# Six pieces of the conditioning product shared out anew: GpSimd takes the first quarter of the rows, VectorE the second and third, TensorE the fourth

## Chip, core and metric

The kernel runs on one core of one Trainium2 chip, as one program. A core has TensorE (PE, matrix products), VectorE (DVE), ScalarE (ACT), GpSimd (POOL) and SyncE (SP), which here only issues transfers. The metric is the device time of one launch in microseconds (us); less is better. The time before is 1813.45 us, the median of three runs that lie between 1813.28 and 1813.73 us.

## What is computed

The program is a two-layer network for 512 tokens of width 2048. In each layer a condition vector `c` gives shift, scale and gate by one product with a wide matrix (adaLN); the input is normalised, scaled and shifted with them, goes through a mixer, and is added back with the gate.

```python
cond = jax.nn.silu(c)                                   # 1 x 2048
for layer in range(2):
    mod = cond @ ada_w[layer] + ada_b[layer]            # 2048 x 6144 matrix, fp32
    shift, scale, gate = jnp.split(mod[:, None, :], 3, axis=-1)
    h = rms_norm(x, norm_w[layer]) * (1.0 + scale) + shift
    y = even_mixer(h, ...) if layer % 2 == 0 else odd_mixer(h, ...)
    x = x + gate * y
return rms_norm(x, final_norm_w)
```

The mixers begin with projections `h @ w_in`. Only the shift and scale of the first layer matter for the change: nothing of the first projection can run before they are there, so their 2048 x 4096 part of `ada_w` (32 MiB, `ada_first`) is streamed in at the very start of the program.

## The kernel before

**Columns and rows.** The 4096 columns of shift and scale are cut into eight blocks e = 0 to 7, each with the 256 shift and the 256 scale columns that two of the sixteen 128-row tiles of `h` need. Blocks 1 to 7 are one piece each, block 0 is two half pieces, so there are nine pieces, `PIECES`, numbered 0 to 8. The 2048 rows of a piece come as four quarters q = 0 to 3 of 1 MiB, each with four row tiles j of 128 rows by 512 columns. Quarter q always lands in the same buffer, `ada_q[q]`: `ada_t`, `x_in0`, `x_in1`, `ada_x`. There is one buffer per quarter, so a quarter of the next piece can only be fetched when that of this piece is used up.

**Who multiplies.** `UNITS[n]` names the quarters of piece n that TensorE takes; VectorE takes those before them. Pieces 0 to 2 are TensorE's alone. In the six pieces 3 to 8 TensorE takes q = 2 and 3 (`ada_products`, L699: four products with a 128x1 stationary column of `silu_c` and 512 moving columns), and VectorE takes q = 0 and 1 (`early_ada`, L1723: eight operations on 128x512 that scale a row tile by a column of `silu_c` and add it up, in `ada_acc` for even blocks and `ada_row` for odd ones). Each of the eight waits for the one before it.

**How a piece is finished.** VectorE adds TensorE's partial rows from PSUM bank `GW` to its own sum (L1796), TensorE adds the 128 partitions up and turns the result into columns (`ada_columns`, L709), VectorE makes `mod` and `modA` of them (L1799, L1801), ScalarE scales and shifts two tiles of `h` and rounds them to `mov_hi` (`affine`, L1290), and VectorE forms the remainder `mov_lo` (`split_lo0`, L1702). Then TensorE can multiply these two tiles with the early weights of seven output blocks (`early(e, part)`, L717, 42 products of 512 columns for each e), whose fp32 weights are split in two by ScalarE (`early_hi`) and VectorE (`early_lo`, L1760, one operation on 128x1792).

**What sets the order.** Everything is written out by hand, each engine has its own fixed list, and semaphores join them. VectorE's list in one piece n is: norm of two tiles (L1700), `early_lo`, the addition L1796, `mod` and `modA`, `early_ada(n+1, 0)`, two `split_lo0`, `early_ada(n+1, 1)`. TensorE's is: the products of the piece with `early(e-1, 1)` behind them, the columns, `early(e-1, 2)`, `early(e-1, 3)`, `early(e, 0)`. SyncE issues all transfers from one list: q = 1 of a piece, the early weights of the block, q = 2, q = 3, and then q = 0 of the next piece (L542 to L552). Each waits until its buffer is free, and whatever stands behind it in the list waits too. GpSimd does nothing before its ten operations at the very end.

After piece 8 TensorE works off the last early products and goes on with the first layer's projections (L688 to L690).

Of the kernel before, what the change touches and what calls it, by code (L numbers as in the profile page):

```python
# [23 lines left out]
NH0 = 8  # L24
# [6 lines left out]
UNITS = [range(0 if e < 2 else 2, 4) for e, _ in PIECES]  # L31
P_USED = [sum(len(u) for u in UNITS[:n]) for n in range(len(PIECES) + 1)]
D_USED = [sum(u[0] for u in UNITS[:n]) for n in range(len(PIECES) + 1)]
# [7 lines left out]
SLOTS = 8  # L41
# [54 lines left out]
def build(nc, t, debug=None):  # L96
    ctx = ExitStack()
    with ctx:
# [154 lines left out]
        zero_ok = sem("zero_ok")  # L253
# [9 lines left out]
        ade_used = sem("ade_used")  # L263
        ada_p_used = sem("ada_p_used")
# [93 lines left out]
        half0_ok = sem("half0_ok")  # L358
# [49 lines left out]
        EW = 2 * NB_E * P  # L408

# [100 lines left out]
        def _(sp):  # L510
# [12 lines left out]
            def first_ada(n, q):  # L523

                (e, h), before = PIECES[n], LAST_PIECE.get(PIECES[n][0] - 1, -1)
                if e > 0 and q in UNITS[before]:
                    sp.wait_ge(ada_p_used, P_USED[before] + UNITS[before].index(q) + 1)
                elif e > 0:
                    sp.wait_ge(ade_used, D_USED[before] + q + 1)
                c = slice(0, 2048) if h is None else slice(h * 1024, h * 1024 + 1024)  # L530
                sp.dma_start(ada_q[q][:, c], ada_first[4 * e + q][:, c]).then_inc(in_piece(n, q)[0], 16)
# [22 lines left out]
            sp.dma_start(sums[:], t["consts2"]).then_inc(in_const, 16)  # L554
            sp.dma_start(const[:], t["consts0"]).then_inc(in_const, 16)
# [112 lines left out]
        def _(pe):  # L668
# [65 lines left out]
            pe.wait_ge(zero_ok, 1)  # L734
# [306 lines left out]
            def head(h, before=None):  # L1041
# [10 lines left out]
                for s in range(NC0 * SLOTS):  # L1052
# [3 lines left out]
                    if p is not None:  # L1056
                        n = AT0[h, 0] + p // SLOTS
                        proj_slot(n, 0, 0, p % SLOTS, bank_out(n) if p % SLOTS == 0 else None,
                                  done=half0_ok if h == NH0 - 1 and s == 8 * SLOTS - 5 else None)
# [195 lines left out]
        def _(act):  # L1255
# [222 lines left out]
            def head(h, before=None):  # L1478
# [9 lines left out]
                for s in range(NC0 * SLOTS):  # L1488
# [5 lines left out]
                    if h == NH0 - 1 and s == 8 * SLOTS - 2:  # L1494
                        act.wait_ge(half0_ok, 1)
                        split_y(0)
                        split_y(1)
# [95 lines left out]
            def group(g, before=None):  # L1593
                st = merged(group_stages(g), group_stages(before) if before is not None else {})
                for s in range(8 * SLOTS):
                    if s % SLOTS == 0 and s > 0:
                        (z1_tanh if s // SLOTS % 2 == 0 else q1_copy)(g, (s // SLOTS - 1) // 2)
                    if g == NG1 - 1 and s == 8 * SLOTS - 3:
                        act.wait_ge(half_ok, 1)
# [54 lines left out]
        def _(dve):  # L1654
# [12 lines left out]
            V.memset(ada_row[:], 0.0).then_inc(zero_ok, 1)  # L1667
# [55 lines left out]
            def early_ada(n, q):  # L1723

                e, acc = PIECES[n][0], ada_acc_of(PIECES[n][0])[:, piece_cols(n)]
                if q == 0:
                    dve.wait_ge(silu_c_ok, 1)
                    wait(dve, ada_col, LAST_PIECE.get(e - 2, -1) + 1)
                else:
                    dve.wait_ge(ade_used, D_USED[n] + q)  # L1730
                dve.wait_ge(*in_piece(n, q))
                for j in range(4):
                    w, c = piece_w(n, q, j), silu_c[:, 4 * q + j:4 * q + j + 1]
                    if j == 0 and q == 0:
                        step(V.tensor_scalar(acc, w, c, None, ALU.mult))
                    else:
                        ins = V.scalar_tensor_tensor(out=acc, in0=w, scalar=c, in1=acc, op0=ALU.mult, op1=ALU.add)
# [45 lines left out]
            for n, (e, h) in enumerate(PIECES):  # L1783
# [23 lines left out]
                if n + 1 < len(PIECES) and UNITS[n + 1][0] > 0:  # L1807
                    early_ada(n + 1, 0)
                for k in ks:
                    split_lo0(k)  # L1810
                if n + 1 < len(PIECES) and UNITS[n + 1][0] > 1:
                    early_ada(n + 1, 1)
# [551 lines left out]
        def _(pool):  # L2364
            pool.wait_ge(fsc_ok, N_POOL)
# [70 lines left out]
```

## Time and profile before

| | us |
|---|---|
| median of 3 runs (lowest, highest) | 1813.45 (1813.28, 1813.73) |
| the profiled execution | 1812.83 |
| its span on the core | 1811.0 |
| TensorE busy / VectorE busy | 1771.9 / 1200.8 |
| ScalarE busy / GpSimd busy | 668.9 / 7.2 |
| columns of the last piece start on TensorE | 121.98 |

All times of the trace count from the start of the span. The profiled execution took 1.8 us more than its span and 0.6 us less than the median. Busy time is the time in which an engine's instructions run; a matmul's end is modelled, so a TensorE busy 98% isn't at its peak 98% of the time. "Granted clock" is the share of TensorE's full clock (2.4 GHz) that it was given in a stretch; 0.50 is the lower level of 1.2 GHz. GpSimd's durations are rough, so the spacing of its instructions is used where there are several.

### The profile page before, as it was taken

The page shows a single profiled execution, that of the slowest core. Times are in us where ns is not written, and L with a number is a line of the kernel's source. Part 1 is how long each engine was busy: PE and PEld are TensorE (multiplying, and loading weights), DVE is VectorE, ACT ScalarE, POOL GpSimd, SP SyncE. Part 2 cuts the span into 40 slices and gives each one's busy share as a digit, 9 for nine tenths or more (in the row PEclk, how much of TensorE's full clock was granted, in tenths as well). Part 3 has the DMA queues.
Part 4 walks back from the last instruction along what each step waited for, and adds up shares of the span by engine and source line. Part 5 has one row for each costly group of instructions (what it writes and reads, how often), then busy time and mean ns, then how long its engine had stood idle before and what let it go on. Part 6 is the DMA issues. An engine that isn't in the chain of part 4 may idle for free.

```text
span 1811.0 us, 28156 instructions
## 1 busy us (share of the span) xinstructions
PE 1771.9 (98%) x11346; PEld 1402.0 (77%) x11346; DVE 1200.8 (66%) x2357; ACT 668.9 (37%) x1467; POOL 7.2 (0%) x14
## 2 busy tenths in 40 slices
PE   7999999999999999999998999899999999999997
PEld 3668777777777777777776788688888888888887
DVE  4866677676858676775757766747777777784333
ACT  4335243343434352433425322423332333353221
POOL 0000000000000000000000000000000000000001
PEclk9999999999999999999999999999999999999999
DMA  9983333342323433233232866343324333324332
GB/s 381 405 321 114 123 116 112 119 144 105 121 107 117 146 105 123 105 111 140 105 117 88 284 232 236 128 146 130 121 105 146 108 135 113 140 82 149 120 116 105
DMA packets 56080, 268.12 MB, mean 148 GB/s; under 512 B 6280, under 2 KB 7944, under 8 KB 35728
## 3 DMA queue, kind: packets, MB, share of 16 engines
q1 hardware_dynamic: 55952, 266.33, 41.0%
q8 instruction: 90, 1.47, 0.3%
q14 instruction: 38, 0.31, 0.0%
HBM read 257.38 MB, written 8.93 MB: 147 GB/s over the span
## 4 chain that ended last, share of the span: by engine, by line
PE 93%; DMA 3%; DVE 2%; SPq 1%; ACT 0%; issue 0%; DVEq 0%
PE psum L688 26%; PE psum L690 24%; PE psum L689 24%; DMA ada_x<-in_ada_first 2%; PE psum L1161 1%; PE psum L1135 1%; PE psum L727 1%; PE psum L965 1%; PE psum L728 1%; PE psum L729 1%; PE psum L983 1%; PE psum L705 1%; PE psum L1146 1%; PE psum L850 1%; PE psum L974 1%; DMA ada_t<-in_ada_late 1%
## 5 line engine op out<-in xcount | busy, mean ns | idle before, releaser
L688 PE MATMUL psum<-mov_hi,w_hi 128*128 128x512 f32 x1984 | 804.7, 406 | 6.5 <-DVE mov_lo L1718 4.7
L690 PE MATMUL psum<-mov_hi,w_lo 128*128 128x512 f32 x1984 | 775.5, 391 | 0.0
L689 PE MATMUL psum<-mov_lo,w_hi 128*128 128x512 f32 x1984 | 774.6, 390 | 0.0
L688 PEld LDWEIGHTS psum<-mov_hi,w_hi 128*128 128x128 f32 x1984 | 373.4, 188 | 108.1 <-issue 31.0
L690 PEld LDWEIGHTS psum<-mov_hi,w_lo 128*128 128x128 f32 x1984 | 373.0, 188 | 81.0
L689 PEld LDWEIGHTS psum<-mov_lo,w_hi 128*128 128x128 f32 x1984 | 373.9, 188 | 67.7
L1663 DVE TENSOR_TENSOR w_lo<-w_raw,w_hi 128x512 fp32r<-128x512 f32 x504 | 336.4, 685 | 96.7 <-ACT w_hi L1268 96.0
L1268 ACT ACTIVATE w_hi<-w_raw 128x512 fp32r<-128x512 f32 x504 | 291.1, 621 | 4.7 <-PE psum L690 4.2
L1679 DVE SCALAR_TENSOR_TENSOR ada_acc<-ada_t,silu_c,ada_acc 128x512 f32<-128x512 f32 x240 | 178.7, 745 | 11.9 <-DMA ada_t<-in_ada_late 4.7
L1538 ACT ACTIVATE osq<-res 128x512 f32<-128x512 f32 x28 | 17.7, 632 | 212.3 <-DVE res L2183 212.3
L1582 ACT ACTIVATE pr<-pr,st 128x128 f32<-128x128 f32 x128 | 49.7, 390 | 118.2 <-DVE st L2262 118.2
L1577 ACT ACTIVATE q<-psum 128x512 f32<-128x512 f32 x16 | 9.6, 597 | 150.3 <-PE psum L690 150.3
L2183 DVE SCALAR_TENSOR_TENSOR res<-psum,mod,ada_t 128x512 f32<-128x512 f32 x14 | 10.5, 750 | 69.9 <-PE psum L690 69.9
L2236 DVE SCALAR_TENSOR_TENSOR both<-dist,const,psum 128x512 f32<-128x512 f32 x64 | 44.9, 743 | 14.2 <-PE psum L1135 12.5
L2254 DVE TENSOR_TENSOR prT<-psum,dist 128x512 f32<-128x512 f32 x64 | 41.1, 684 | 14.2 <-PE psum L1146 14.2
L727 PE MATMUL psum<-mov_hi,w_hi 128*128 128x512 f32 x112 | 46.1, 411 | 3.9 <-DVE mov_lo L1705 3.9
L1414 ACT ACTIVATE pa<-pa,stat 128x128 f32<-128x128 f32 (+3 forms) x60 | 33.1, 552 | 36.6 <-DVE stat L2049 36.6
L2276 DVE SCALAR_TENSOR_TENSOR res<-psum,res 128x512 f32<-128x512 f32 x16 | 11.1, 692 | 53.4 <-PE psum L1161 53.4
L1420 ACT ACTIVATE AT<-psum 128x128 f32<-128x128 f32 (+3 forms) x32 | 14.0, 437 | 86.6 <-PE psum L974 86.6
L1384 ACT ACTIVATE XX<-psum 128x128 f32<-128x128 f32 x16 | 4.4, 278 | 110.8 <-PE psum L850 110.8
L728 PE MATMUL psum<-mov_lo,w_hi 128*128 128x512 f32 x112 | 44.3, 396 | 0.0
L729 PE MATMUL psum<-mov_hi,w_lo 128*128 128x512 f32 x112 | 44.1, 394 | 0.0
(347 smaller groups left out, 1751.0 us busy)
## 6 DMA issues: line engine op xcount, KB each, us to landing
w_raw<-in_w_pack SPq DMA_DIRECT2D x126, 1024.0 KB, 4.9
ada_t<-in_ada_late SPq DMA_DIRECT2D x128, 512.0 KB, 5.7
x_in<-in_ada_first SPq DMA_DIRECT2D x14, 1024.0 KB, 9.3
w_raw<-in_w_early SPq DMA_DIRECT2D x8, 896.0 KB, 9.8
ada_t<-in_ada_first SPq DMA_DIRECT2D x7, 1024.0 KB, 7.9
ada_x<-in_ada_first SPq DMA_DIRECT2D x7, 1024.0 KB, 11.5
res<-in_x_t SPq DMA_DIRECT2D x4, 1024.0 KB, 8.3
xr<-in_x_t SPq DMA_DIRECT2D x16, 256.0 KB, 4.1
```

The source lines that it names most:

```text
L688: mm(PJ[r], w_hi[r][:, ks], mov_hi[:, kt], start=(j == 0), stop=False)
L689: mm(PJ[r], w_hi[r][:, ks], mov_lo[:, kt], start=False, stop=False)
L690: ins = mm(PJ[r], w_lo[r][:, ks], mov_hi[:, kt], start=False, stop=(j == KC - 1))
L727: mm(EARLY[b], w_hi[e % 2][:, ks], mov_hi[:, kt], start=(k == 0), stop=False)
L728: mm(EARLY[b], w_hi[e % 2][:, ks], mov_lo[:, kt], start=False, stop=False)
L729: ins = mm(EARLY[b], w_lo[e % 2][:, ks], mov_hi[:, kt], start=False, stop=(k == KC - 1))
L1268: f(w_hi[r][:, c], w_raw[r][:, c], ACT.Copy).then_inc(w_hi_ok, 1)
L1582: f(pr[u % 2][:, n * P:n * P + P], pr[u % 2][:, n * P:n * P + P], ACT.Exp, scale=-1.0, bias=st1[u % 2][:, n:n + 1], accum_out=st1[u % 2][: ...
L1663: V.tensor_tensor(w_lo[r][:, c], w_raw[r][:, c], w_hi[r][:, c].bitcast(F32), ALU.subtract)\
L1679: ins = V.scalar_tensor_tensor(out=ada_acc[:], in0=w, scalar=c, in1=ada_acc[:], op0=ALU.mult, op1=ALU.add)
L2236: V.scalar_tensor_tensor(out=both[r][:], in0=dist1[:, hf * 512:hf * 512 + 512], scalar=con("slope1")[:, g * GH + 2 * w + r:g * GH + 2 * w ...
L2254: ins = V.tensor_tensor(tile4(prT[u % 2][:, j * T:j * T + T]), tile4((TR, OA)[u % 2]), part, ALU.mult)
```

## The change

- `UNITS` gives TensorE only the last quarter, q = 3, of pieces 3 to 8.
- VectorE takes q = 1 in the place in its list where it took q = 0, and q = 2 where it took q = 1. The sum now starts with q = 1. The first operation of q = 2 takes `pool_sum` as its addend, not its own sum.
- GpSimd takes q = 0. For each piece it makes four products into `pool_sum` or `pool_tmp` and adds three of them up, then adds VectorE's sum of q = 1 to it (eight operations on 128x512). It begins when q = 0 has landed and VectorE is through with q = 2 of the piece before, since that reads `pool_sum`.
- `pool_sum` and `pool_tmp` lie in the space of the constants `const`, whose transfer therefore waits for VectorE's last q = 2.
- SyncE issues q = 0 of the next piece when GpSimd's fourth product of this one is done, q = 1 and q = 2 when VectorE is through with them.
- TensorE's very first matmul, which clears bank `GW`, waits for `silu_c` instead of for a memset of its own; two semaphores of layer code are merged into one that counts further. Neither changes an order.

```diff
-UNITS = [range(0 if e < 2 else 2, 4) for e, _ in PIECES]
+UNITS = [range(0 if e < 2 else 3, 4) for e, _ in PIECES]
 P_USED = [sum(len(u) for u in UNITS[:n]) for n in range(len(PIECES) + 1)]
-D_USED = [sum(u[0] for u in UNITS[:n]) for n in range(len(PIECES) + 1)]
+G_USED = [sum(u[0] > 0 for u in UNITS[:n]) for n in range(len(PIECES) + 1)]
+D_USED = [sum(u[0] for u in UNITS[:n]) - G_USED[n] for n in range(len(PIECES) + 1)]
...
+        pool_sum, pool_tmp = const[:, 0:ADA_W], const[:, ADA_W:2 * ADA_W]
...
                 elif e > 0:
-                    sp.wait_ge(ade_used, D_USED[before] + q + 1)
+                    if q == 0:
+                        wait(sp, pool_used, G_USED[before + 1])
+                    else:
+                        sp.wait_ge(ade_used, D_USED[before] + q)
...
+            sp.wait_ge(ade_used, D_USED[-1])
             sp.dma_start(const[:], t["consts0"]).then_inc(in_const, 16)
...
-                if q == 0:
+                if q == 1:
                     dve.wait_ge(silu_c_ok, 1)
                     wait(dve, ada_col, LAST_PIECE.get(e - 2, -1) + 1)
                 else:
-                    dve.wait_ge(ade_used, D_USED[n] + q)
+                    dve.wait_ge(pool_acc, G_USED[n + 1])
...
-                    if j == 0 and q == 0:
+                    if j == 0 and q == 1:
                         step(V.tensor_scalar(acc, w, c, None, ALU.mult))
                     else:
-                        ins = V.scalar_tensor_tensor(out=acc, in0=w, scalar=c, in1=acc, op0=ALU.mult, op1=ALU.add)
+                        before = pool_sum if j == 0 else acc
+                        ins = V.scalar_tensor_tensor(out=acc, in0=w, scalar=c, in1=before, op0=ALU.mult, op1=ALU.add)
...
                 if n + 1 < len(PIECES) and UNITS[n + 1][0] > 0:
-                    early_ada(n + 1, 0)
+                    early_ada(n + 1, 1)
                 for k in ks:
                     split_lo0(k)
                 if n + 1 < len(PIECES) and UNITS[n + 1][0] > 1:
-                    early_ada(n + 1, 1)
+                    early_ada(n + 1, 2)
...
+            step = Chain(pool, g_step)
+
+            def early_ada(n):
+
+                acc = (ada_acc, ada_row)[PIECES[n][0] % 2][:]
+                pool.wait_ge(*in_piece(n, 0))
+                wait(pool, ade_used, D_USED[n])
+                for j in range(4):
+                    w, c = piece_w(n, 0, j), silu_c[:, j:j + 1]
+                    ins = nc.gpsimd.tensor_scalar(pool_tmp if j > 0 else pool_sum, w, c, None, ALU.mult)
+                    if j == 3:
+                        ins.then_inc(pool_used, 1)
+                        pool.wait_ge(pool_used, G_USED[n + 1])
+                    else:
+                        step(ins)
+                    if j > 0:
+                        step(nc.gpsimd.tensor_tensor(pool_sum, pool_sum, pool_tmp, ALU.add))
+                pool.wait_ge(ade_used, D_USED[n] + 1)
+                nc.gpsimd.tensor_tensor(pool_sum, pool_sum, acc, ALU.add).then_inc(pool_acc, 1)
+
+            pool.wait_ge(silu_c_ok, 1)
+            for n in range(len(PIECES)):
+                if UNITS[n][0] > 0:
+                    early_ada(n)
```

GpSimd's list, which before begins with the ten operations of the end, now has this for piece 3, and the same for pieces 4 to 8. A name in brackets is the semaphore that the instruction waits on: `in_ada_p0` is the landing of q = 0, `ade_used` counts VectorE's finished quarters, `g_step` is GpSimd's own last operation.

```order
L2383 TENSOR_SCALAR const<-ada_t,silu_c 128x512 [waits in_ada_p0,silu_c_ok]
L2383 TENSOR_SCALAR const<-ada_t,silu_c 128x512 [waits g_step]
L2390 TENSOR_TENSOR const<-const 128x512 [waits g_step]
L2383 TENSOR_SCALAR const<-ada_t,silu_c 128x512 [waits g_step]
L2390 TENSOR_TENSOR const<-const 128x512 [waits g_step]
L2383 TENSOR_SCALAR const<-ada_t,silu_c 128x512 [waits g_step]
L2390 TENSOR_TENSOR const<-const 128x512 [waits pool_used]
L2392 TENSOR_TENSOR const<-const,ada_acc 128x512 [waits ade_used,g_step]
```

The last of the eight waits for VectorE's q = 1 (`ade_used`), and VectorE's q = 2 waits for it.

VectorE's list from the first quarter of piece 3 to the addition that closes the piece, before:

```order
L1735 TENSOR_SCALAR ada_acc<-ada_t,silu_c 128x512 [waits in_ada_p0,ada_col,silu_c_ok]
L1737 SCALAR_TENSOR_TENSOR ada_acc<-ada_t,silu_c,ada_acc 128x512 [waits v_step] x3
L1705 TENSOR_TENSOR mov_lo<-sq,mov_hi 128x512 [waits hi_ok] x2
L1737 SCALAR_TENSOR_TENSOR ada_acc<-x_in,silu_c,ada_acc 128x512 [waits in_ada_p1,ade_used]
L1737 SCALAR_TENSOR_TENSOR ada_acc<-x_in,silu_c,ada_acc 128x512 [waits v_step] x3
L1700 TENSOR_TENSOR hh<-res,rstd 128x512 [waits lo_ok] x2
L1763 TENSOR_TENSOR w_lo<-w_raw,w_hi 128x1792 [waits whe_ok]
L1796 TENSOR_TENSOR ada_acc<-psum,ada_acc 128x512 [waits ade_used,ada_p_used]
```

And now:

```order
L1743 TENSOR_SCALAR ada_acc<-x_in,silu_c 128x512 [waits in_ada_p1,ada_col,silu_c_ok]
L1746 SCALAR_TENSOR_TENSOR ada_acc<-x_in,silu_c,ada_acc 128x512 [waits v_step] x3
L1713 TENSOR_TENSOR mov_lo<-sq,mov_hi 128x512 [waits hi_ok] x2
L1746 SCALAR_TENSOR_TENSOR ada_acc<-x_in,silu_c,const 128x512 [waits in_ada_p2,pool_acc]
L1746 SCALAR_TENSOR_TENSOR ada_acc<-x_in,silu_c,ada_acc 128x512 [waits v_step] x3
L1708 TENSOR_TENSOR hh<-res,rstd 128x512 [waits lo_ok] x2
L1772 TENSOR_TENSOR w_lo<-w_raw,w_hi 128x1792 [waits whe_ok]
L1805 TENSOR_TENSOR ada_acc<-psum,ada_acc 128x512 [waits ade_used,ada_p_used]
```

VectorE has as many operations as before, in the same places; each quarter that it waits for is the next later one in the order of the transfers, and its second quarter also waits for GpSimd.

SyncE's list for one piece of the six, before:

```order
L531 DMA ada_t<-in_ada_first 128x2048 [waits ade_used]
L531 DMA x_in<-in_ada_first 128x2048 [waits ade_used]
L536 DMA w_raw<-in_w_early 128x1792 [waits wle_ok]
L531 DMA x_in<-in_ada_first 128x2048 [waits ada_p_used]
L531 DMA ada_x<-in_ada_first 128x2048 [waits ada_p_used]
```

And now:

```order
L538 DMA ada_t<-in_ada_first 128x2048 [waits pool_used]
L538 DMA x_in<-in_ada_first 128x2048 [waits ade_used]
L543 DMA w_raw<-in_w_early 128x1792 [waits wle_ok]
L538 DMA x_in<-in_ada_first 128x2048 [waits ade_used]
L538 DMA ada_x<-in_ada_first 128x2048 [waits ada_p_used]
```

The order of the transfers is the same; `ada_t` now waits for GpSimd, and the second `x_in` for VectorE instead of TensorE.

## Rows read from the trace of the kernel before

**Rows 1.** The page: busy time and instructions; TensorE's busy tenths in 40 slices.
```profile
PE 1771.9 (98%) x11346; PEld 1402.0 (77%) x11346; DVE 1200.8 (66%) x2357; ACT 668.9 (37%) x1467; POOL 7.2 (0%) x14
...
PE   7999999999999999999998999899999999999997
```

**Rows 2.** Busy time by stretch: us, busy (instructions) by engine, granted clock, DMA share, GB/s.
```profile
56.70:69.20 12.50, 12.50 (x70) 9.00 (x68) 10.88 (x17) 4.49 (x5) 0.00 (x0) 1.00 0.99 394
```

**Rows 3.** Timeline of VectorE, one piece: start, us, instruction, idle before it.
```profile
67.98 0.68 DVE L1796 TENSOR_TENSOR ada_row<-psum,ada_row 128x512 f32<-128x512 f32 x1
70.04 0.16 DVE L1799 TENSOR_TENSOR mod<-psum,params 128x4 f32<-128x4 f32 x1 [1.38 <-PE psum L714]
...
70.35 0.48 DVE L1735 TENSOR_SCALAR ada_acc<-ada_t,silu_c 128x512 f32<-128x512 f32 x1
...
70.87 2.33 DVE L1737 SCALAR_TENSOR_TENSOR ada_acc<-ada_t,silu_c,ada_acc 128x512 f32<-128x512 f32 x3
73.11 1.29 DVE L1705 TENSOR_TENSOR mov_lo<-sq,mov_hi 128x512 fp32r<-128x512 f32 x2
74.32 3.11 DVE L1737 SCALAR_TENSOR_TENSOR ada_acc<-x_in,silu_c,ada_acc 128x512 f32<-128x512 f32 x4
77.34 1.29 DVE L1700 TENSOR_TENSOR hh<-res,rstd 128x512 f32<-128x512 f32 x2
78.55 2.02 DVE L1763 TENSOR_TENSOR w_lo<-w_raw,w_hi 128x1792 fp32r<-128x1792 f32 x1
80.48 0.68 DVE L1796 TENSOR_TENSOR ada_acc<-psum,ada_acc 128x512 f32<-128x512 f32 x1
```

**Rows 4.** The chain that ended last: start, us, what; products and columns, pieces 3 to 8.
```profile
56.71 0.79 PE psum L714 x8
65.09 1.83 PE psum L705 x16
...
79.48 11.67 DMA ada_x<-in_ada_first
```

**Rows 5.** Timeline, end of the last piece: TensorE's columns wait for VectorE.
```profile
121.24 0.69 DVE L1796 TENSOR_TENSOR ada_row<-psum,ada_row 128x512 f32<-128x512 f32 x1 [1.31 <-PE psum L705]
123.08 0.16 DVE L1799 TENSOR_TENSOR mod<-psum,params 128x4 f32<-128x4 f32 x1 [1.14 <-PE psum L714]
...
121.98 1.05 PE L714 MATMUL psum<-ones,ada_row 128*128 128x1 f32 x8 [0.81 <-DVE ada_row L1796]
```

**Rows 6.** Piece 3's transfers: SyncE's timeline, then KB each and us to landing.
```profile
34.47 0.33 SPq L531 DMA_DIRECT2D ada_t<-in_ada_first  x1
35.33 0.33 SPq L531 DMA_DIRECT2D x_in<-in_ada_first  x1
41.33 0.33 SPq L531 DMA_DIRECT2D x_in<-in_ada_first  x1
...
ada_t<-in_ada_first SPq DMA_DIRECT2D x1, 1024.0 KB, 9.2
...
x_in<-in_ada_first SPq DMA_DIRECT2D x1, 1024.0 KB, 10.8
...
x_in<-in_ada_first SPq DMA_DIRECT2D x1, 1024.0 KB, 9.5
```

**Rows 7.** TensorE around its longest idle stretch: timeline, then stretches as in rows 2.
```profile
48.09 0.77 PE L727 MATMUL psum<-mov_hi,w_hi 128*128 128x512 f32 x1 [3.94 <-DVE mov_lo L1705]
...
48.00:51.00 3.00, 2.91 (x7) 2.37 (x8) 2.89 (x5) 1.70 (x1) 0.00 (x0) 0.50 0.99 412
51.00:54.00 3.00, 3.00 (x22) 1.20 (x21) 3.00 (x4) 0.00 (x0) 0.00 (x0) 0.93 1.02 418
```

**Rows 8.** GpSimd's two operations, and VectorE's beside it (ns least/median/most; first and last start).
```profile
0.24 0.10 POOL L2425 MEMSET const-float32-0.0<- 128x1 f32 x1 [0.24 <-issue]
...
1792.03 3.54 POOL L2369 TENSOR_TENSOR out_t<-res,rs 128x256 f32<-128x256 f32 x5 [1791.58 <-ACT rs L1650]
...
L2358 DVE SCALAR_TENSOR_TENSOR out_t<-res,params,psum x22: 476/476/483, 1791.6 to 1806.7; 128x256 f32<-128x256 f32 x22
```

More of the change, by code:

```diff
@@ L252, in build @@
         ss_d = sem("ss_d")
-        zero_ok = sem("zero_ok")
         rstd_ok = sem("rstd_ok")
@@ L263, in build @@
         ade_used = sem("ade_used")
+        g_step = sem("g_step")
+        pool_used = sem("pool_used")
+        pool_acc = sem("pool_acc")
         ada_p_used = sem("ada_p_used")
@@ L357, in build @@
         half_ok = sem("half_ok")
-        half0_ok = sem("half0_ok")
         vup_ok = sem("vup_ok")
@@ L731, in early @@
                         ins.then_inc(proj_e, 1)
-            pe.wait_ge(zero_ok, 1)
+            pe.wait_ge(silu_c_ok, 1)
             mm(GW, ada_row[:, 0:P], ada_row[:], start=True, stop=True)
@@ L1058, in head @@
                         proj_slot(n, 0, 0, p % SLOTS, bank_out(n) if p % SLOTS == 0 else None,
-                                  done=half0_ok if h == NH0 - 1 and s == 8 * SLOTS - 5 else None)
+                                  done=half_ok if h == NH0 - 1 and s == 8 * SLOTS - 5 else None)
             head(0)
@@ L1494, in head @@
                     if h == NH0 - 1 and s == 8 * SLOTS - 2:
-                        act.wait_ge(half0_ok, 1)
+                        act.wait_ge(half_ok, 1)
                         split_y(0)
@@ L1598, in group @@
                     if g == NG1 - 1 and s == 8 * SLOTS - 3:
-                        act.wait_ge(half_ok, 1)
+                        act.wait_ge(half_ok, 2)
                         split_y1(range(0, 2))
@@ L1666, in _ @@
             V.memset(ones, 1.0)
-            V.memset(ada_row[:], 0.0).then_inc(zero_ok, 1)
+            V.memset(ada_row[:], 0.0)
             dve.wait_ge(in_par, 16)
```

## The prediction, made before the changed kernel was timed

> **What bounds the kernel now.** I read the page first: TensorE is busy in 1771.9 of 1811.0 us, and in every slice but the first and the last it is at nine or ten tenths [rows 1]. So a change at the beginning counts for the whole program by one number: when TensorE gets the columns of the last piece, at 121.98 us [rows 5]. What follows runs on TensorE without a gap that the change touches, so each us by which this moves is a us of the result. The question is only what the six pieces 3 to 8 take.
>
> Next I took one piece, in the view by stretch and in VectorE's timeline. A piece lasts 12.50 us, and three things fill it at once. TensorE is busy in all 12.50 us, and the DMA engines at 0.99 [rows 2]. VectorE goes from one closing addition (67.98) to the next (80.48) with a single idle time of 1.38 us, in which it waits for the columns [rows 3]: addition 0.68, wait 1.38, `mod` and `modA` 0.31, first quarter 2.76, two remainders 1.21, second quarter 3.02, two norms 1.21, `early_lo` 1.93, sum 12.50. The chain of waits changes between TensorE's products and the landing of `ada_x` [rows 4], as it does where several things are equally late. The reader should see that relief for TensorE alone can't shorten a piece by much: VectorE's round and the transfers are as long.
>
> **The change, part by part.**
>
> *TensorE gives up q = 2.* Both quarters took 1.83 us of it [rows 4], so one is 0.92, and six are 5.5 us. A piece costs it 12.50 - 0.92 = 11.6 us. This is the most that the change can win, if nothing else were in the way.
>
> *VectorE does as many operations as before*, eight per piece at the same places. The columns need not queue behind other products any more, as at the last piece before, where VectorE waits for them 1.14 us [rows 5] and not 1.38 [rows 3]. Its round is then 12.50 - 0.24 = 12.26 us if nothing slows it. So VectorE becomes the bound in any case, and of the 0.92 us at most 0.24 are left.
>
> *GpSimd's eight operations.* The trace has it at work in ten operations of 128x256 alone. Five take 3.54 us, 0.70 each, and a memset with nothing in it takes 0.10 [rows 8]. A product with one operand of 512 columns reads as many numbers as such an operation with two of 256: I take 0.70. An addition of 128x512 is twice the work behind the 0.10: 1.30. Bounds for each are 0.70 and 1.40, the same row once and twice. Four and four make 8.0 us a piece, between 5.6 and 11.2. A page of the Trainium skill, GPSIMD Engine Reference, section Performance versus the Vector engine, gives 4497 ns for an addition of 2048 columns; an estimate of a quarter of it, 1.1 us, would make the sum below some 4 us less.
>
> *Can GpSimd work beside VectorE?* This decides the case, and the trace doesn't show it. VectorE is busy 10.88 of 12.50 us [rows 2]; all of that but the addition from PSUM and `mod` and `modA` reads two operands from SBUF, or one at 0.48 us for 512 columns, against 0.75 for the others [rows 3]. GpSimd reads SBUF through nearly all of its 8.0. The nearest row is at the very end: beside five GpSimd operations VectorE's 22 take 476 ns each, least and median alike [rows 8], so nothing is stretched. But these read their second operand from PSUM. The lower bound of the cost is therefore zero (side by side), the upper one the whole 8.0 us (in turns). I take the upper one: two readers of SBUF with 10 and 8 us of work don't fit in 12.5 if they share any part of the way, and a one-operand operation that is a third shorter than a two-operand one of the same size says that VectorE's reads, not its arithmetic, set its time.
>
> The Trainium skill has a rule here that speaks against the change: SBUF — State Buffer, section Who interferes with whom, says that VectorE and GpSimd share one pair of SBUF ports, that a VectorE instruction with two SBUF inputs contends with a GpSimd one that reads SBUF, and that the later of the two waits for the whole instruction of the other. Rows 8 agree with its other half, that one SBUF input doesn't contend; the first half no row here shows. By the rule the sum is the one in turns below, by the row alone the one side by side.
>
> *A piece in turns.* While GpSimd has work, each engine waits for the other's instruction. Free for GpSimd are only the times in which VectorE doesn't read two operands from SBUF: its addition 0.68 and its wait 1.14, together 1.8 and with a rest of `mod` 1.9 us. So 8.0 - 1.9 = 6.1 us come on top: 12.26 + 6.1 = 18.36 us a piece. GpSimd then has 18.36 us for 8.0 of work and is no bound itself; TensorE's 11.6 and the transfers' 12.5 aren't either.
>
> *Piece 3 in turns.* Its `ada_t` lands at 34.47 + 9.2 = 43.7, its q = 1 at 35.33 + 10.8 = 46.1, its q = 2 at 41.33 + 9.5 = 50.8 [rows 6]. GpSimd does two products and an addition up to 46.4. From there its other five (0.70 + 1.30 + 0.70 + 1.30 + 1.30 = 5.3 us) and VectorE's q = 1 and remainders (2.76 + 1.21 = 3.97) take turns: 55.7. Then q = 2, 3.02, with GpSimd waiting: 58.7. Norms and `early_lo` 3.14 with GpSimd's first two products for piece 4 between them, 1.4, and the addition 0.68: 63.9. The columns start at 64.0 instead of 56.7 [rows 4], 7.3 us later.
>
> *The sum.* Five more pieces at 18.36 are 91.8, less 1.4 in the last, which has no GpSimd products behind it: columns of piece 8 at 64.0 + 90.4 = 154.4 instead of 121.98, +32.4 us. The profiled execution took 1812.83, its span 1811.0; by it the time is 1845.2, by the median 1813.45 + 32.4 = **1845.9 us**. With all operations at 0.70 GpSimd's 5.6 us make a piece 16.0 and the sum +19; with products at 0.90 and additions at 1.40, 9.2 us, it is +39; at 1.40 throughout +51.
>
> *What costs nothing.* The transfer of `ada_t` is issued later, behind four products and two additions, and q = 1, weights, q = 2, q = 3 stand behind it in SyncE's list. At 18.36 us a piece the queue has 6 us of slack for that; side by side GpSimd frees it 5.4 to 6 us after landing, when one quarter is still on its way, so the DMA engines don't run dry. If the cover were gone it would cost the time by which GpSimd is late, at most some 3 us a piece. The constants arrive later by as much as the end of VectorE's last quarter, and VectorE wants them after the last piece, behind two remainders that wait for ScalarE; up to 2 us of VectorE's time, covered by the 30 early products that TensorE still has. The first matmul waits for `silu_c` instead of a memset and still ends before the next one needs the engine.
>
> **Rivals.**
>
> *Side by side (not slower).* Rows 8 speak for it. Piece 3 then: GpSimd from 43.7, 6.7 us for seven and 1.3 for the last, 51.7; q = 2 to 54.7; norms, `early_lo`, addition to 58.6; columns at 58.65, +1.9. Five pieces at 12.26: 119.95, which is 2.0 us earlier than now, since the last two pieces before waited for `ada_x` and these wait less. 1811.4 us. If GpSimd's products cost 1.30 too, its own round with q = 2 (4 x 1.30 + 3 x 1.30 + 1.30 + 3.02 = 13.4) sets the piece, and it is +6: 1819. It decides from the point at which VectorE's instructions keep their 0.75 beside GpSimd's.
>
> *Half and half.* The engines hinder each other only for part of an instruction: a piece of 15.3, piece 3 by 4.6 later, in all +15, 1828.6 us.
>
> *In turns, and TensorE at the lower clock.* In turns TensorE idles 6.8 us a piece. After 3.94 us of idling its granted clock is 0.50, seven products take 2.91 us, 0.42 each, and then it is back at 0.93 [rows 7]. So I expect it to lose 1 to 2 us of its 6.8 spare ones. If it stayed at 1.2 GHz all through a piece, 42 products at 0.42 and the rest would take some 20 us, more than 18.36: +8 on the sum, 1854 us. The quick return in rows 7 speaks against it.
>
> *The change wins what TensorE gives up.* It would need VectorE's round to shrink too, down to 11.6: at most -5.5, 1808. Nothing in rows 3 gets shorter.
>
> **How the numbers follow.** In turns 0.52 (1832 to 1858), with the lower clock 0.10 (1848 to 1864), half and half 0.15 (1819 to 1832), side by side 0.18 (1809.8 to 1819), a win 0.05. The time is that of the likeliest, 1845.9. For 8 in 10 the range leaves out the win, the best part of side by side and the top of the clock case: 1815 to 1858. About 0.2%, 3.6 us, is what a measurement of this kernel can tell from no change: faster than 1809.8 has 0.05, within it 0.13 (side by side without slow products), slower 0.82.
>
> **What would show it.** Right: additions L1805 of pieces 4 to 8 some 18 us apart; L1746 at a mean well over 0.75 us, or idle times between its four; GpSimd's operations spread over the piece, none of the 128x512 additions under 1.0; DMA share near 0.7 there. Side by side would show L1746 at 0.75 and the additions 12.3 apart. Wrong on size only: GpSimd's operations far from 0.70 and 1.30. Wrong altogether: `ada_t` issued so late that VectorE waits for transfers, or TensorE at 0.50 for whole pieces.

## The result, and the profile after

The changed kernel takes 1846.55 us, the median of five runs (1845.58 to 1847.38), against 1813.73 (five runs) for the kernel before: 1.018 times as long, with a 95% interval of 1.0168 to 1.0191. The profiled execution took 1846.54 us, its span 1844.7. The forecast was 1845.9 us, within 1815 to 1858.

The page of the changed kernel, busy time, four of the lines in 40 slices and the shares of the chain that ended last, answers to [rows 1]:

```profile
PE 1783.4 (97%) x11298; PEld 1414.3 (77%) x11298; DVE 1214.3 (66%) x2357; ACT 669.1 (36%) x1467; POOL 90.9 (5%) x62
...
PE   7679999999999999999999999999999999999997
...
POOL 0872000000000000000000000000000000000001
PEclk9788999999999999999999999999999999999999
DMA  9674233433333333333332776443333324323432
...
PE 89%; POOL 5%; DVE 3%; DMA 1%; SPq 0%; issue 0%; ACT 0%; DVEq 0%; POOLq 0%
```

GpSimd's work lies in the second and third slice, with a rest in the fourth. TensorE falls to six and seven tenths there, its clock to seven and eight, the DMA engines to six and seven. GpSimd now has 5% of the chain, where it had nothing: the six pieces run through it. One piece as a stretch, beside [rows 2]:

```profile
64.50:82.80 18.30, 15.35 (x58) 11.45 (x58) 12.97 (x19) 4.49 (x5) 14.36 (x9) 0.78 0.72 283
```

A piece lasts 18.3 us and not 12.5, and nothing is busy in all of it: TensorE has 15.35 at a clock of 0.78, VectorE 12.97, GpSimd 14.36, the DMA engines 0.72. The chain of waits through one piece says what it waits for (start, us, what; the pieces of "issue" between are 0.02 to 0.12 us each):

```profile
78.53 0.76 DVE ada_row L1746
...
79.45 2.39 POOL const L2383
...
81.93 2.35 POOL const L2383
...
84.35 1.27 POOL const L2390
...
85.71 1.83 POOL const L2383
...
87.62 1.52 POOL const L2390
...
89.23 2.40 POOL const L2383
...
91.72 1.30 POOL const L2390
...
93.09 1.31 POOL const L2392
...
94.42 0.76 DVE ada_acc L1746
```

From one second quarter of VectorE to the next it is GpSimd all the way: eight operations, 14.95 us from 79.45 to 94.40, then VectorE's four with 3.1 us and a hand-over each way, together 18.26. VectorE's timeline in the same piece, which answers to [rows 3]:

```profile
82.76 0.68 DVE L1805 TENSOR_TENSOR ada_row<-psum,ada_row 128x512 f32<-128x512 f32 x1
85.39 0.16 DVE L1808 TENSOR_TENSOR mod<-psum,params 128x4 f32<-128x4 f32 x1 [1.96 <-PE psum L722]
...
86.23 3.45 DVE L1746 SCALAR_TENSOR_TENSOR ada_acc<-x_in,silu_c,ada_acc 128x512 f32<-128x512 f32 x3
89.60 1.70 DVE L1713 TENSOR_TENSOR mov_lo<-sq,mov_hi 128x512 fp32r<-128x512 f32 x2
94.42 0.75 DVE L1746 SCALAR_TENSOR_TENSOR ada_acc<-x_in,silu_c,const 128x512 f32<-128x512 f32 x1 [3.12 <-POOL const L2392]
95.21 2.33 DVE L1746 SCALAR_TENSOR_TENSOR ada_acc<-x_in,silu_c,ada_acc 128x512 f32<-128x512 f32 x3
97.45 1.29 DVE L1708 TENSOR_TENSOR hh<-res,rstd 128x512 f32<-128x512 f32 x2
98.66 2.43 DVE L1772 TENSOR_TENSOR w_lo<-w_raw,w_hi 128x1792 fp32r<-128x1792 f32 x1
```

It is held up by GpSimd, but by far less than GpSimd's 14.36 us: three operations take 3.45 instead of 2.33, two remainders 1.70 instead of 1.29, `early_lo` 2.43 instead of 2.02, together 1.9 us; the norms keep their 1.29. And it stands idle for 3.12 us waiting for GpSimd's last addition, which the forecast did not have, and 1.96 instead of 1.38 us for the columns. The columns, end of piece 2 and of piece 8:

```profile
44.90 1.05 PE L722 MATMUL psum<-ones,ada_row 128*128 128x1 f32 x8 [0.81 <-DVE ada_row L1802]
...
155.94 1.05 PE L722 MATMUL psum<-ones,ada_row 128*128 128x1 f32 x8 [3.27 <-DVE ada_row L1805]
```

The last columns come at 155.94 instead of 121.98 [rows 5], 34.0 us later, and the span is 33.7 longer: all of the loss lies ahead of this point. 1.8 us of it are there before GpSimd does anything (44.90 against 43.09 before). They are not GpSimd's: its first product starts at 44.94, and in the profiled executions of the thirteen kernels here the columns of piece 2 start anywhere from 42.8 to 45.3 us, at 42.8 and 42.9 in e10 and e2, which have the same change. What moves them was not looked into.

### The profile page after: what moved, and what is told of

The parts are those of the page before. It is cut to its first block, busy times and chain, and to the rows that moved or that the text cites. A ratio compares the mean times of both kernels' runs of the same rounds, so it can differ in the third digit from the quotient of the medians.

```text
span 1844.7 us, 28120 instructions
## 1 busy us (share of the span) xinstructions
PE 1783.4 (97%) x11298; PEld 1414.3 (77%) x11298; DVE 1214.3 (66%) x2357; ACT 669.1 (36%) x1467; POOL 90.9 (5%) x62
## 4 chain that ended last, share of the span: by engine, by line
PE 89%; POOL 5%; DVE 3%; DMA 1%; SPq 0%; issue 0%; ACT 0%; DVEq 0%; POOLq 0%
PE psum L696 26%; PE psum L698 24%; PE psum L697 24%; POOL const L2383 3%; PE psum L1169 1%; POOL const L2390 1%; PE psum L1143 1%; PE psum L973 1%; DMA ada_x<-in_ada_first 1%; PE psum L991 1%; PE psum L1154 1%; PE psum L858 1%; PE psum L982 1%; PE psum L879 1%; DVE ada_acc L1746 0%; DVE ada_row L1746 0%
## 5 line engine op out<-in xcount | busy, mean ns | idle before, releaser
L2402 POOL TENSOR_TENSOR out_t<-res,rs 128x256 f32<-128x256 f32 x10 | 7.0, 737 | 1684.3 <-ACT rs L1658 1684.3
L2383 POOL TENSOR_SCALAR const<-ada_t,silu_c 128x512 f32<-128x512 f32 x24 | 51.7, 2153 | 62.9 <-DMA ada_t<-in_ada_first 44.5
L2245 DVE SCALAR_TENSOR_TENSOR both<-dist,const,psum 128x512 f32<-128x512 f32 x64 | 44.9, 742 | 14.2 <-PE psum L1143 12.5
```

Source lines behind the costliest of these rows:

```text
L2245: V.scalar_tensor_tensor(out=both[r][:], in0=dist1[:, hf * 512:hf * 512 + 512], scalar=con("slope1")[:, g * GH + 2 * w + r:g * GH + 2 * w ...
L2383: ins = nc.gpsimd.tensor_scalar(pool_tmp if j > 0 else pool_sum, w, c, None, ALU.mult)
```

## The experiments

Two readings of this profile stood against each other. **A:** GpSimd's own round (products, additions, VectorE's second quarter) sets the piece. **B:** the forecast as it stood, VectorE's round with GpSimd's instructions added to it. Each ratio compares with executions of the kernel before from the same rounds; their medians lie between 1812.72 and 1813.90 us, so differences of 1 to 2 us between two experiments say little.

### e1: GpSimd's products as two-operand multiplications

```diff
-ins = nc.gpsimd.tensor_scalar(pool_tmp if j > 0 else pool_sum, w, c, None, ALU.mult)
+ins = nc.gpsimd.tensor_tensor(pool_tmp if j > 0 else pool_sum, w, c.to_broadcast([P, ADA_W]), ALU.mult)
```

> The changed kernel with GpSimd's four products per piece made by a two-operand multiplication (the column of silu_c repeated over 512 columns) instead of a one-operand multiplication by a column; nothing else differs. In the changed kernel's trace a piece lasts 18.24 us and its one-operand products take 1.7 to 1.9 us where VectorE is idle, its two-operand additions 1.26 to 1.30. Theory A, GpSimd's own round sets the piece (products, additions, VectorE's second quarter, one after the other): a product drops from about 1.8 to 1.3, a piece to 16.2 us, the whole by some 10 to 12 us, to 1835. Theory B, the forecast as it stood (VectorE's round sets the piece and every GpSimd instruction that reads is added to it): an instruction with two operands holds VectorE up for longer than one with one, so the piece gets longer, 0.6 us for each of four, and the time is 1858.

Measured: 1844.15 us, 1.0171 (1.0156 to 1.0187). GpSimd and VectorE in one piece of it:

```profile
77.12 2.80 POOL L2383 TENSOR_TENSOR const<-ada_t,silu_c 128x512 f32<-128x512 f32 x2 [3.72 <-DVE ada_row L1746]
80.00 2.92 POOL L2390 TENSOR_TENSOR const<-const 128x512 f32<-128x512 f32 x1
83.00 1.04 POOL L2383 TENSOR_TENSOR const<-ada_t,silu_c 128x512 f32<-128x512 f32 x1
...
89.44 1.60 POOL L2392 TENSOR_TENSOR const<-const,ada_acc 128x512 f32<-128x512 f32 x1 [0.69 <-DVE ada_acc L1746]
...
84.50 4.80 DVE L1746 SCALAR_TENSOR_TENSOR ada_acc<-x_in,silu_c,ada_acc 128x512 f32<-128x512 f32 x3
```

The products fell even to 1.04 and 1.40, but neither number was met: 1844, not 1835 and not 1858. The gain was given back in two places. An addition that met `early_lo` took 2.92 us, and VectorE's three operations 4.80 where they took 3.45. VectorE is now so late that GpSimd waits for it (0.69). VectorE's round, 17.6 us, sets the piece here, with GpSimd's little shorter, and a faster form that reads more costs VectorE more.

### e2: GpSimd out of VectorE's chain

```diff
-                    dve.wait_ge(pool_acc, G_USED[n + 1])
+                    dve.wait_ge(ade_used, D_USED[n] + 1)
...
-                        before = pool_sum if j == 0 else acc
+                        before = acc
...
+                    dve.wait_ge(pool_acc, G_USED[n + 1])
+                    step(V.tensor_tensor(acc, acc, pool_sums[n % 2], ALU.add))
...
-                wait(pool, ade_used, D_USED[n])
+                wait(pool, ada_row_ok, n - 1)
...
-                nc.gpsimd.tensor_tensor(pool_sum, pool_sum, acc, ALU.add).then_inc(pool_acc, 1)
```

GpSimd's sum lies in one of two other buffers here, and the constants' transfer waits for GpSimd's last addition.

> The changed kernel with GpSimd taken out of VectorE's chain: VectorE's second quarter adds to its own sum, GpSimd keeps its sum in one of two buffers, and VectorE adds it by one operation more (0.7 us) just before the closing addition. GpSimd then has seven operations per piece, not eight. Theory A: the wait of 3.1 us for GpSimd goes, and so does GpSimd's wait of 3.3 us for VectorE; what sets the piece next is VectorE's round, 12.26 + 0.68 + some 2 us by which GpSimd stretches it, about 15 us, or GpSimd's seven operations, 4 x 2.1 + 3 x 1.35 + gaps, 13 us. Five pieces save 3.2 us each and the first some 4: 1826. Theory B: VectorE's round is the bound already and gets 0.7 us longer in six pieces, GpSimd's last addition falls away (1.3): 1843 to 1850.

Measured: 1838.18 us, 1.0140 (1.0124 to 1.0155). It gains, against B, but 8 us and not 20. VectorE's timeline:

```profile
80.65 3.56 DVE L1747 SCALAR_TENSOR_TENSOR ada_acc<-x_in,silu_c,ada_acc 128x512 f32<-128x512 f32 x3
84.14 2.38 DVE L1714 TENSOR_TENSOR mov_lo<-sq,mov_hi 128x512 fp32r<-128x512 f32 x2
86.44 4.44 DVE L1747 SCALAR_TENSOR_TENSOR ada_acc<-x_in,silu_c,ada_acc 128x512 f32<-128x512 f32 x4
90.80 1.29 DVE L1709 TENSOR_TENSOR hh<-res,rstd 128x512 f32<-128x512 f32 x2
...
93.94 0.68 DVE L1807 TENSOR_TENSOR ada_acc<-ada_acc,sqx 128x512 f32<-128x512 f32 x1
94.66 0.69 DVE L1808 TENSOR_TENSOR ada_acc<-psum,ada_acc 128x512 f32<-128x512 f32 x1
```

The idle time before the second quarter is gone, as A says. But the second quarter had been undisturbed while GpSimd waited for it; now it takes 4.44 us and not 3.1. VectorE's round is the bound, held up by 3.6 us a piece and not by the 2 that I had read off.

### e3: both edits

> Both edits together: GpSimd out of the chain, and its products by the two-operand form. Theory A: once GpSimd is out of the chain its speed is no longer what sets the piece, so this is within 3 us of the same kernel with the slow products, about 1825. If it is some 10 us faster than that one, GpSimd's seven operations still set the piece. Theory B: 1850 or more.

Measured: 1853.37 us, 1.0219 (1.0200 to 1.0239), the slowest of all, 15 us behind e2. Expectation A failed on its number; its mechanism needs the correction of e1: with VectorE's round as the bound, what counts is not how long GpSimd takes but how long it holds VectorE up. Here two norms take 3.22 us instead of 1.29:

```profile
78.76 3.22 DVE L1709 TENSOR_TENSOR sq<-res,rstd 128x512 f32<-128x512 f32 x2
81.91 2.86 DVE L1773 TENSOR_TENSOR w_lo<-w_raw,w_hi 128x1792 fp32r<-128x1792 f32 x1
```

### e10, e11 and e4: fewer row tiles for GpSimd

```diff
-                for j in range(4):
+                for j in range(1, 4):
```

In e11 it is `range(2, 4)`, in e4 the fourth tile alone; the first product of each goes to `pool_sum`. All three leave rows of the product out, so they measure and are no versions to use.

> The changed kernel with GpSimd making three of its four products a piece (the first row tile of the first quarter is left out of the computation), so six operations a piece instead of eight. Theory A (GpSimd's own round sets the piece): the product and the addition that go lie on the chain that sets the piece, 1.8 to 2.4 + 1.3 + 0.2 us of gaps, and VectorE waits 3.1 us for GpSimd in each piece, which goes first; so a piece falls from 18.24 by about 3.3 to 15.0, and six pieces by 18 to 20 us: 1827 to 1829. Theory B (VectorE's round sets it, GpSimd's reading is added): a one-operand product costs VectorE 0.2 us and an addition 0.6 to 0.9, so at most 1.1 us a piece: 1840.

> The same with two of the four products (two row tiles left out), four operations a piece. Under both theories VectorE's round sets the piece now, with one product made a piece lasted 14.5 us: one product and one addition more cost 0.8 to 1.1 us by VectorE, less what of them falls into its waits. 1818 to 1823, little below the kernel with three; were GpSimd's round still the bound, it would fall by as much again as from four to three.

> The changed kernel with GpSimd making only one of its four products per piece (the fourth row tile; the other three row tiles of the first quarter are left out of the computation), so two GpSimd operations a piece instead of eight. It shows what TensorE's relief and the new order of quarters are worth when GpSimd costs next to nothing. Theory A: GpSimd's round is 2 + 1.3 + 3.1 us and sets nothing; VectorE's round does, 12.26 plus 0.4 to 0.9 of hindrance, and piece 3 begins later since VectorE's quarters land later: 1812 to 1817. Theory B: 12.26 + 0.7 + 1.3 - 1.9, 12.4 a piece, 1812. Neither expects the 5.5 us that TensorE gives up to come back as time.

| GpSimd operations a piece | us | ratio to before (interval) | less than the one above |
|---|---|---|---|
| 8 (the change) | 1846.55 | 1.018 (1.0168 to 1.0191) | |
| 6 (e10) | 1829.19 | 1.0088 (1.0073 to 1.0103) | 17.4 |
| 4 (e11) | 1821.58 | 1.0048 (1.0031 to 1.0065) | 7.6 |
| 2 (e4) | 1817.75 | 1.0024 (1.0015 to 1.0033) | 3.8 |

This speaks for A. The first product and addition taken away bring 17.4 us (forecast by A 18 to 20, by B at most 7), the next only the 7.6 and 3.8 of a VectorE that is read against. By itself the total doesn't exclude a B in which each instruction counts with its full measured length, six times 1.57 + 1.27, 17 us; e8 below does, where seven products of 1.57 us make a piece 1.6 us longer. In e10 the waits have changed sides, first two lines GpSimd, third VectorE:

```profile
82.79 1.61 POOL L2392 TENSOR_TENSOR const<-const,ada_acc 128x512 f32<-128x512 f32 x1 [0.69 <-DVE ada_acc L1746]
88.14 4.81 POOL L2383 TENSOR_SCALAR const<-ada_t,silu_c 128x512 f32<-128x512 f32 x2 [3.75 <-DVE ada_acc L1746]
...
84.87 0.74 DVE L1746 SCALAR_TENSOR_TENSOR ada_acc<-x_in,silu_c,const 128x512 f32<-128x512 f32 x1
```

VectorE begins its second quarter without the 3.12 us of waiting, and a piece lasts 15.7 us, not the 15.0 of the expectation: the two remainders before it now take 2.4 us instead of 1.7. And in e4, VectorE's timeline shows what is left with two operations:

```profile
88.81 0.16 DVE L1808 TENSOR_TENSOR mod<-psum,params 128x4 f32<-128x4 f32 x1 [1.85 <-PE psum L722]
...
91.89 2.39 DVE L1713 TENSOR_TENSOR mov_lo<-hh,mov_hi 128x512 fp32r<-128x512 f32 x2
...
98.42 2.43 DVE L1772 TENSOR_TENSOR w_lo<-w_raw,w_hi 128x1792 fp32r<-128x1792 f32 x1
```

Even so small a share makes the remainders 1.1 us and `early_lo` 0.4 us longer, and the 5.5 us of work that TensorE gave up don't come back as time: 1817.75 is over the 1813 of before, just above the 1812 to 1817 of the expectation.

### e7: TensorE's relief alone

```diff
-UNITS = [range(0 if e < 2 else 2, 4) for e, _ in PIECES]
+UNITS = [range(0 if e < 2 else 3, 4) for e, _ in PIECES]
...
                     early_ada(n + 1, 1)
+                    early_ada(n + 1, 2)
```

> TensorE's relief alone: VectorE takes the quarters 0, 1 and 2 of pieces 3 to 8, twelve operations instead of eight, and GpSimd nothing. Both theories: VectorE's round is 12.26 + 3.0 = 15.3 us a piece, 3 us for six pieces, less the 3.3 us which the last two pieces lost to transfers before: 1828. That would be 18 us less than the changed kernel, although VectorE does half as much again.

Measured: 1827.2 us, 1.0077 (1.0061 to 1.0094), as forecast. VectorE's closing additions lie 15.4 us apart. Doing GpSimd's share itself costs VectorE 3 us a piece; having GpSimd do it costs 5.7.

### e5, e6, e8 and e9: GpSimd beside the kernel before

These measure what GpSimd costs VectorE when neither waits for the other. GpSimd works on scratch in the place of the constants:

```diff
...
+            for n in range(3, 7):
+                pool.wait_ge(*in_piece(n, 0))
+                wait(pool, ade_used, D_USED[n])
+                for j in range(4):
+                    step(G.tensor_scalar(g_b, g_a, silu_c[:, j:j + 1], None, ALU.mult))
+                    if j > 0:
+                        step(G.tensor_tensor(g_b, g_b, g_a, ALU.add))
+                step(G.tensor_tensor(g_b, g_b, g_a, ALU.add))
```

> The kernel before, unchanged in its work, with GpSimd beside it doing in pieces 3 to 6 the same eight operations on 128x512 on scratch of its own; nobody waits for them but the constants' transfer. Before that, at about 17 us when VectorE is idle, one product of each form and one addition alone. It measures what GpSimd's reading costs VectorE by itself. Alone I expect 1.7 to 1.9 us for the one-operand product, 1.3 for the two-operand one, 1.3 for the addition. Whole instructions in turns: VectorE loses most of GpSimd's busy time, four pieces by 8 to 10 us, 1845 to 1855. Hindrance in part, as the stretched instructions of the changed kernel add up to (about 2 us a piece): 4 x 2 less what is slack, 1818 to 1823, and the operations have the same stretched durations, a two-operand VectorE one beside a GpSimd addition at up to 1.65. Side by side: 1813.7, all VectorE instructions at 0.75.

> The same with eight memsets of 128x512 a piece instead: GpSimd writes and reads nothing. If it is the reading that hinders VectorE, VectorE's operations keep their durations and the time is that of the kernel before, 1813.7 within 2 us. If any GpSimd instruction does, it is some 4 us or more above that.

> The kernel before with GpSimd beside it in pieces 3 to 6, now eight one-operand products of 128x512 a piece on scratch of its own, nothing waits for them but the constants. With the mixed eight (four products, four additions) a piece grew by 4.3 us; with VectorE's instructions by 0.9 to 0.95 us beside an addition, which leaves about 0.2 for a product. If what VectorE loses is the time in which GpSimd reads its second operand or both, eight products cost about 8 x 0.2 = 1.6 us a piece, four pieces 6: 1819. If whole instructions took turns, these are longer alone (1.57) than the additions (1.27), and it would be slower than the kernel with eight additions.

> The same with eight two-operand additions a piece. By reading time: 8 x 0.9 = 7.2 us, less what falls into VectorE's 1.4 us of waiting, a piece about 19, four pieces +24 to +29: 1837 to 1842. By whole instructions in turns: 8 x 1.27 = 10 us a piece and less than with the eight products. GpSimd's additions should stretch to 2.9 beside VectorE's 2.0 us operation on 128x1792.

| GpSimd's eight operations in each of four pieces | us | ratio (interval) |
|---|---|---|
| memsets (e6) | 1813.18 | 1.0002 (0.9993 to 1.0012) |
| one-operand products (e8) | 1817.84 | 1.0026 (1.0016 to 1.0035) |
| four products, four additions (e5) | 1830.1 | 1.0087 (1.0072 to 1.0102) |
| two-operand additions (e9) | 1834.72 | 1.0121 (1.0105 to 1.0138) |

GpSimd's timeline in e5, one operation of each form while VectorE was idle:

```profile
16.98 1.57 POOL L2375 TENSOR_SCALAR const<-const,silu_c 128x512 f32<-128x512 f32 x1 [15.16 <-DVE sqx L1751]
18.63 1.04 POOL L2376 TENSOR_TENSOR const<-const,silu_c 128x512 f32<-128x512 f32 x1
19.75 1.27 POOL L2377 TENSOR_TENSOR const<-const 128x512 f32<-128x512 f32 x1
```

A one-operand product of 128x512 costs 1.57 us alone, more than the 1.27 of an addition and the 1.04 of a product with a repeated column. VectorE's three operations of the first quarter take 2.33 us before [rows 3]. VectorE's timeline in e5 has them, and four of another quarter:

```profile
82.10 3.55 DVE L1741 SCALAR_TENSOR_TENSOR ada_acc<-ada_t,silu_c,ada_acc 128x512 f32<-128x512 f32 x3
87.19 4.92 DVE L1741 SCALAR_TENSOR_TENSOR ada_acc<-x_in,silu_c,ada_acc 128x512 f32<-128x512 f32 x4
```

VectorE's timeline in e8:

```profile
74.08 2.63 DVE L1741 SCALAR_TENSOR_TENSOR ada_acc<-ada_t,silu_c,ada_acc 128x512 f32<-128x512 f32 x3
```

And in e9:

```profile
67.95 5.03 DVE L1741 SCALAR_TENSOR_TENSOR ada_row<-ada_t,silu_c,ada_row 128x512 f32<-128x512 f32 x3
```

The order memset, product, mixed, addition is that of how much GpSimd reads, and not that of how long it takes: the longest instruction costs VectorE less than the additions do. In one piece e8 adds 1.6 us for about seven products (71.34 to 85.46 between two closing additions, less 12.5), 0.23 each, and e9 adds 5.1 us for about seven additions (63.73 to 81.36), some 0.7 each.

These means hide how one instruction meets another. e9's timeline has a single pair, and one operation of VectorE with one operand:

```profile
84.00 1.50 POOL L2378 TENSOR_TENSOR const<-const 128x512 f32<-128x512 f32 x1
84.38 1.67 DVE L1741 SCALAR_TENSOR_TENSOR ada_acc<-ada_t,silu_c,ada_acc 128x512 f32<-128x512 f32 x1
...
66.43 1.48 DVE L1739 TENSOR_SCALAR ada_row<-ada_t,silu_c 128x512 f32<-128x512 f32 x1
```

GpSimd's addition had 1.12 us left when VectorE's operation began, and this took 0.92 us more than its 0.75. It is so throughout e9, e5 and e1: an operation that begins inside a two-operand one of GpSimd loses what is left of that, less 0.1 to 0.2 us. Beside a product it is otherwise: in the changed kernel `early_lo` begins at 98.66 with 1.4 us of a product left and loses 0.4, a two-operand operation that finds 0.4 us of a product left loses nothing, and one that finds 2.0 left keeps its time while the product takes 2.4. So additions and VectorE's operations do take turns, almost whole; a product holds VectorE up for a part of its time only. In the changed kernel's piece above one addition (0.9) and three products (0.2, 0.4, 0.4) are met so, which is the 1.9 us. The line at 66.43 shows that VectorE's one-operand operation is held up by an addition too, 1.48 instead of 0.48.

e5 came out above its 1818 to 1823: nothing there let VectorE's second quarter pass undisturbed, so a piece grew by 4.3 us and not by 2. All of GpSimd's time added to VectorE's, 1845 to 1855, is refuted. e6 shows that it is the reading that hinders: beside memsets VectorE's two-operand operations keep 0.75 and the time stays. Only VectorE's one-operand operation grew a little there, to 0.70 us at 72.56 instead of 0.48. e8 came in at the expected 1819 within 1.5 us, e9 2 us under its range.

No run has a fused multiply-and-add on GpSimd, which would make five operations of eight. No version beats the kernel before: of those that compute everything e7 is the nearest, 0.8% slower, and it leaves GpSimd idle.

## Why the prediction came out as it did

**The total was right by luck; the balance behind it was not.** With GpSimd's operations at the lengths that they have alone, 11.4 us a piece, the mechanism of the forecast would have given more than the +51 us that it states for 11.2, over 1864 us and out of its range. Point by point:

- *The one number that counts is when the last columns come.* Right: 34.0 us later there, 33.7 in the span.
- *TensorE's relief wins nothing, since VectorE's round is as long.* Borne out: e4 and e7 give back none of the 5.5 us, and e7's piece is VectorE's round, 15.4 us by a forecast of 15.3. A version with TensorE relieved and VectorE's work and pace unchanged was not run.
- *GpSimd's price: a product 0.70, an addition 1.30, together 8.0 us.* The addition was right, 1.27 alone. The product failed: 1.57 alone (e5, and the changed kernel's first one, which starts at 44.94 while VectorE is idle) and 2.15 on the mean in the changed kernel, over the upper bound of 1.40. The row that I took it from had two operands and half the width; I had held a one-operand operation for the lighter one because it reads less. The eight take 13.9 us on the mean of the six pieces, not 8.0.
- *In turns, each GpSimd instruction added to VectorE's round, 6.1 us a piece.* This is the step that failed. VectorE's instructions grew by 1.9 us a piece in the changed kernel, since products hold it up for a part of their time only and much of GpSimd's work falls into times in which VectorE stands idle; what filled the rest is its wait of 3.1 us for GpSimd and 0.8 more for the columns than the 1.14 of the forecast.
- *"GpSimd then has 18.36 us for 8.0 of work and is no bound itself."* Failed, as the wait of 3.12 us shows, and e10 in which it is gone and with it 17.4 us. The prediction has this loop in its rival *side by side* (13.4 us), but not in the piece in turns, where it would have left GpSimd 18.36 - 3.02 = 15.3 us. GpSimd can't begin a piece before VectorE's second quarter of the last one, and VectorE's second quarter waits for GpSimd; so GpSimd's work and that quarter stand end to end. By the prices alone, 4 x 1.57 + 4 x 1.27 is 11.4 us, with gaps of 0.08 and hand-over some 12.2, and with the quarter's 3.1 about 15.3 us. The other 2.9 us of the 18.2 are GpSimd held up by VectorE: its products at 1.8 and 2.4 instead of 1.57. So nearly half of the 5.7 us that a piece grew is GpSimd's length in that loop, and half is contention.
- *Piece 3 later by 7.3, five pieces at 18.36 less 1.4.* From the columns of piece 2 to those of piece 3 it took 20.33 us (44.90 to 65.23) against 13.46 before, 6.9 more, and the other five 90.7 against a forecast of 90.4. The forecast put 6.1 us on VectorE's 12.26; what came on top is 1.9 of hindrance, 3.1 of waiting for GpSimd and 0.8 of waiting for the columns, 5.8. The hindrance was too high by 4.2 us and two waits that the sum lacks make up 3.9; that they nearly cancel is chance. The fit of the sum is no proof of its terms.
- *Side by side* was refuted by e5, though [rows 8] spoke for it, and those rows did not have a second SBUF operand. *Half and half* is nearest to what VectorE suffers. *TensorE at the lower clock* holds in part: 0.78 in the piece shown, and its set of columns, at a clock of 0.50, takes 1.87 us instead of 1.05, which VectorE waits for (1.96 instead of 1.38). In the changed kernel this hides behind the wait for GpSimd. Where VectorE's round is the bound it would count; the wait of 1.85 us in e4's line is another thing, as that set took 0.95 us and began 0.9 us after VectorE's addition had ended.
- *The transfers don't become the bound.* Right: DMA share 0.72.
- The reading that TensorE is at nine or ten tenths in every slice but the first and the last is not quite that of [rows 1]: two slices stand at eight. They lie far behind the change, and nothing hangs on them.

The rule of the Trainium skill (SBUF — State Buffer, section Who interferes with whom) foresaw that a VectorE instruction with two SBUF inputs and a GpSimd one that reads hinder each other and that one which only writes doesn't. The runs agree with both: e5, e9 and e6. By that rule the later of the two waits for the whole instruction of the first. The additions come near to that: in e9 VectorE's operation loses 0.92 us with 1.12 left of the addition. The products don't: VectorE loses 0.4 us with 1.4 left. And that one SBUF input doesn't contend, as the prediction took from it and from [rows 8], isn't general: 1.48 instead of 0.48 us at 66.43 in e9. The Trainium skill (GPSIMD Engine Reference, section Instruction dispatch) says that GpSimd's two operands come through one read port in turn. The order of e8 and e9 agrees with that; that VectorE is held only while GpSimd reads is my reading of it and not shown by itself.

## What to carry to other kernels

Before an engine is given spare work, look for the loop that this closes: here GpSimd could start only after VectorE's last step, and that step waited for GpSimd, so its length counted in full although it was the least loaded engine. Price an operation by a row of its own kind, since its cost on GpSimd went neither by operands nor by bytes. And beside a busy VectorE, count what GpSimd reads: a faster form that reads more made the whole 15 us slower where VectorE's round was the bound (e3 against e2), and won 2 us at most where GpSimd's was (e1).

## What was not expected of the hardware

- On GpSimd a product of 128x512 fp32 by a column of scalars takes 1.57 us, the same product written with the column repeated as a second operand 1.04, an addition 1.27 (e5). Memsets of the size follow each other every 4.77 / 8 = 0.60 us (e6).
- VectorE's operation that begins inside a GpSimd addition loses almost all that is left of it (0.92 of 1.12 us, e9), but only 0.4 of the 1.4 us left of a product, though the product is the longer one.
- GpSimd is held up as well: its addition took 2.92 instead of 1.27 beside VectorE's 2 us operation (e1), while VectorE's norms beside a product kept their time and the product took 2.4.
- TensorE's eight small column products take 1.87 us at a granted clock of 0.50 and 1.05 at 1.00, so that an engine with time to spare still makes its neighbour wait longer. Idle time just before them doesn't tell which it will be: in the changed kernel TensorE stood idle 2.91 us before the first of these two sets and 3.49 before the second (stretches as in rows 2):

```profile
83.49:85.36 1.87, 1.87 (x9) 1.87 (x9) 0.00 (x0) 0.00 (x0) 1.79 (x2) 0.50 1.01 421
101.74:102.79 1.05, 1.05 (x9) 1.05 (x10) 0.00 (x0) 0.00 (x0) 0.97 (x2) 1.00 0.99 421
```
